# Bias table's spread over 128 rows moved behind the load of the turned state-space inputs

### Which function is being tuned?

```python
proj = h @ w_in[l]
ssm_u, ssm_z, q, k, v, attn_z, q_idx, k_idx, w_idx = jnp.split(proj, split_points, axis=-1)
y_ssm = s5_mixer(ssm_u, ...) * jax.nn.silu(ssm_z)
y_attn = dsa_mixer(q, k, v, q_idx, k_idx, w_idx, q_gain, k_gain, rel_bias) * jax.nn.silu(attn_z)
...
bias = rel_bias[t5_causal_bucket(jnp.maximum(dist, 0))]      # 32 buckets, 8 heads
logits = logits + jnp.transpose(bias, (0, 1, 3, 2))
...
y = y_ssm ++ y_attn;  x = x + gate * (y @ w_out[l])
```

### What was edited?

Three lines move within GpSimd's program. The spread of the bias table is issued behind the load of `ut` instead of ahead of the stores of u, and the wait for it stands directly before the load that reads the spread rows.

```diff
             pool.dma_start(ki[64:128, :], ki[0:64, :]).then_inc(ki_doubled, 16)
-            pool.wait_ge(w_high, 4)
-            pool.dma_start(bias_rows.ap(), bass.AP(bias_dram, 0, [[0, P], [1, HEADS * BIAS_LEN]])
-                           ).then_inc(bias_spread, 16)
-            pool.wait_ge(bias_spread, 16)
             pool.wait_ge(u_act, 4)
...
             pool.dma_start(ut[:, :, :].rearrange("p g k -> p (g k)"), u_dram.ap()).then_inc(ut_loaded, 16)
+            pool.dma_start(bias_rows.ap(), bass.AP(bias_dram, 0, [[0, P], [1, HEADS * BIAS_LEN]])
+                           ).then_inc(bias_spread, 16)
             pool.wait_ge(rel_used, 24)
...
             pool.wait_ge(y_psum, 4)
+            pool.wait_ge(bias_spread, 16)
             pool.dma_start(bias[:, :, :], bass.AP(
```

### What does the profiler show before the change?

The page is one execution under the profiler, slowest core; times in us unless marked ns, Lnnn a source line. Parts: engine busy times, 40 slices in busy tenths (PEclk is TensorE's granted clock), DMA queues, the critical chain, the costliest instruction groups (busy, mean ns, idle before and its releaser), DMA issues.

```text
span 672.9 us, 9789 instructions; the slowest of 8 cores (656.2 to 672.9 us)
## 1 busy us (share of the span) xinstructions
PE 630.9 (94%) x3845; PEld 422.2 (63%) x3845; DVE 367.9 (55%) x776; ACT 243.0 (36%) x422; POOL 23.0 (3%) x40
## 2 busy tenths in 40 slices
PE   6599959999999998989899999999999999999996
PEld 5478846678976775656688555555797784443321
DVE  4679987899989569988646246443131113110000
ACT  4334436557211744566834218433220020020001
POOL 0000013010200000000100000000000000000000
PEclk9699989999999899999989899898999988998889
DMA  8993883511643611100699488998696999999995
GB/s 230 305 311 121 137 222 67 177 64 65 83 92 148 251 62 63 63 28 36 214 307 348 142 319 256 330 350 290 218 279 242 312 345 323 340 335 307 341 328 192
DMA packets 36717, 145.43 MB, mean 216 GB/s; under 512 B 4920, under 2 KB 5512, under 8 KB 32048
## 3 DMA queue, kind: packets, MB, share of 16 engines
q1 hardware_dynamic: 33968, 133.91, 60.1%
q0 software_dynamic: 2704, 10.91, 7.9%
HBM read 142.14 MB, written 3.95 MB: 217 GB/s over the span
## 4 chain that ended last, share of the span: by engine, by line
PE 74%; DMA 12%; DVE 8%; ACT 3%; issue 2%; SPq 1%; DVEq 0%; ACTq 0%
PE bank L720 68%; DMA w_raw<-wstream 4%; DMA w_raw<-own_stream 3%; PE bank L1141 2%; DMA ada_a<-wstream 2%; DMA ada_b<-wstream 2%; PE bank L1151 1%; DVE w_lo L2374 1%; PE bank L1158 1%; DVE score L2243 1%; DVE sgb L2361 1%; DVE small L2242 1%; DMA gate_w<-wstream 1%; PE bank L896 1%; DVE y_lo L2003 1%
## 5 line engine op out<-in xcount | busy, mean ns | idle before, releaser
L720 PE MATMUL bank<-h_hi,w_hi 128*128 128x512 f32 (+1 forms) x176 | 71.2, 405 | 0.0
L720 PE MATMUL bank<-h_hi,w_lo 128*128 128x512 f32 (+1 forms) x176 | 67.7, 385 | 0.0
L720 PE MATMUL bank<-h_lo,w_hi 128*128 128x512 f32 (+1 forms) x176 | 67.7, 384 | 0.0
L720 PE MATMUL bank<-ring_r,own_x 128*64 128x512 f32 x176 | 42.3, 624 | 0.0
L720 PEld LDWEIGHTS bank<-h_hi,w_hi 128*128 128x128 f32 x176 | 33.6, 191 | 13.3 <-issue 7.9
L720 PEld LDWEIGHTS bank<-h_hi,w_lo 128*128 128x128 f32 x176 | 33.6, 191 | 6.1
L720 PE MATMUL bank<-y_hi,w_hi 128*128 128x512 f32 x80 | 34.6, 433 | 2.4 <-DVE y_lo L2003 2.4
L720 PEld LDWEIGHTS bank<-h_lo,w_hi 128*128 128x128 f32 x176 | 33.7, 191 | 5.1
L1978 DVE TENSOR_TENSOR w_lo<-w_raw,w_hi 128x2048 fp32r<-128x2048 f32 (+1 forms) x14 | 29.9, 2135 | 9.4 <-ACT w_hi L1398 8.8
L1398 ACT CAST w_hi<-w_raw 128x2048 fp32r<-128x2048 f32 (+1 forms) x17 | 30.6, 1800 | 10.5 <-DMA w_raw<-wstream 9.6
L720 PE MATMUL bank<-y_lo,w_hi 128*128 128x512 f32 x80 | 33.5, 418 | 0.0
(11 more groups left out here) (467 smaller groups left out, 1321.4 us busy)
## 6 DMA issues: line engine op xcount, KB each, us to landing
ring_r<-own_stream SPq DMA_DIRECT2D x84, 512.0 KB, 13.1
w_raw<-wstream SPq DMA_DIRECT2D x19, 1024.0 KB, 6.1
ring_x<-own_stream SPq DMA_DIRECT2D x24, 512.0 KB, 11.7
ring_h<-own_stream SPq DMA_DIRECT2D x24, 512.0 KB, 17.4
w_raw<-own_stream SPq DMA_DIRECT2D x18, 512.0 KB, 18.4
ada_a<-wstream SPq DMA_DIRECT2D x4, 1024.0 KB, 15.9
ada_b<-wstream SPq DMA_DIRECT2D x4, 1024.0 KB, 16.7
gate_w<-wstream SPq DMA_DIRECT2D x4, 1024.0 KB, 5.8
```

The source lines that it names most:

```text
L720: return pe.matmul(out, lhsT, rhs, start=start, stop=stop)
```

### What were the times without the change?

| what | value |
|---|---|
| median time of 3 runs | 669.09 us (668.32 to 672.03) |
| time of the profiled execution | 674.72 us |
| its span on the slowest core, core 7 | 672.9 us |
| spans of the eight cores | 656.2 to 672.9 us |
| TensorE busy on core 7 | 630.9 us, 94% |
| TensorE busy in 86 to 95, 95 to 104, 104 to 116 us | 5.00 of 9, 5.08 of 9, 12.00 of 12 us |
| granted TensorE clock in the same stretches | 0.98, 0.64, 1.00 of full speed |
| TensorE busy in 95 to 104 us on cores 0, 3 and 4 | 5.57, 6.56, 1.58 of 9 us |

### What was expected?

TensorE was taken to set the time, except for one hole. Removing 6.6 us of wait plus 1 to 1.5 us from the clock gives about 8 us, perhaps 1 us lost to a late landing: 662.0 us, range 657.5 to 666.5.

### Did it help?

Run time went down by 0.64%.

| | before | changed |
|---|---|---|
| median of 14 executions each | 669.25 us | 676.05 us |
| median of the compared ones of the changed kernel | | 664.50 us (six, 664.03 to 667.25) |
| ratio of the compared ones | | 0.9936, 95% interval 0.9917 to 0.9954 |

In some executions of every kernel a pair of cores or more runs at a granted clock near 0.94 or lower and ends some 9 us late or more (eight of the 14 of the changed kernel, two of the 14 of the kernel before); the ratios and the medians of compared executions leave these out, and the means over pairs leave out such pairs. By the compared executions the changed kernel is 0.64% faster: 0.0064 x 669.1 = 4.3 us, to about 664.8 us. The forecast was 662.0 us.

What follows compares the result with a forecast made beforehand.

Steps and rivals of the forecast that it cites:

- the chain runs over ScalarE's order: First q tile's split: ScalarE waits until 94.90 us, the copies stand behind it, so TensorE idles 7.10 us in the turning.
- the spread costs nearly nothing at its new place: Behind the load of ut, about 108 to 136 us: only the second k tile's load is hit; perhaps 1 us lost.
- about 8 us: Whole gain at the turning: 6.6 us of removed wait plus 1 to 1.5 us from full clock.
- The 6.6 us for the hole: Before the second batch of turning matmuls: of 7.10 us idle, about 0.5 remains for two copies out of PSUM.
- The 1 to 1.5 us for the turning at full clock: Stretch after the hole, granted clock 0.64: turning at full clock gives another 1 to 1.5 us.
- Everything behind it shifts along: After the turning: all later work, weight loads included, moves earlier with the gain of about 8 us.
- the 1 us set aside for a late landing: Second k tile: landing near 140 us against its split at about 139 us loses perhaps 1 us.
- cores with a small hole cap the gain: Cores with a smaller hole, such as core 0, gain less and may become the slowest; no size given.

### Why was the prediction right, and where it was off?

The cores end in pairs (0 and 1, 2 and 3 and so on), one of them several microseconds after its partner; the later ones set the time. Times below are counted from the start of a core's span. The turning is a series of small matmuls on the state-space matrices, between which ScalarE copies their results; the split of a weight tile is ScalarE's copy of its high part and VectorE's subtraction of its low part; the spread is the transfer that was moved, 128 rows of the bias table.

**Main cause.** The time fell by 0.64% (ratio 0.9936, about 4.3 us of 669) because a transfer of 2,560 KB no longer runs beside the load of the first q weight tile. Beside it, on core 7 of the first profile, that load took 27.2 us, ScalarE stood 9.59 us at the tile's split, the copies behind the split were late, and TensorE idled for 7.10 us in the turning. With the spread moved, the load took 6.5 us and the wait 0.57 us. With the spread left at its old place and cut to 9 of 128 rows, the wait fell to 0.57 us on all cores too, and the time to 0.995 of before (0.9928 to 0.9972). So the size of the transfer beside the tile was the cause and not GpSimd's order.

**That the chain runs over ScalarE's order** held. With the spread left in place and the split put behind the copies, the wait at the turning was 0.57 us as well. That kernel was no faster: on all eight cores the q matmuls then waited 3.11 us for the split, and the granted clock fell to about half behind that wait, which cost another 2.4 to 2.7 us.

**That the spread costs nearly nothing at its new place** held, and better than forecast (about 1 us). The second k tile, forecast to land near 140 us and to be split near 139 us, landed at 137.6 us on the slowest core and was split at 141.4 us; TensorE was busy for 33.53 of the 34 us from 116 to 150 us, with the whole spread and with 9 rows. From a load near 90 us to one near 151 us, a stretch that holds the whole spread, six cores took 60.3 to 60.4 us with it, and as long with 9 rows. By the ends of the later cores the whole spread gained 2.9 us over before and the one of 9 rows 3.7 us, each with a standard error of 0.4 to 0.5 us, which does not tell a price of 0.8 us from nothing.

**The size failed: "about 8 us", less 1 us for the new place, measured 4.3 us.** Of the forecast's terms:
- The 6.6 us for the hole were read from core 7 alone, one of the two longest waits of that profile (0.57 to 7.42 us over its cores, 5.7 us in the mean on the four that end later in their pairs). A second profile of the same kernel showed 0.78 to 7.29 us and 5.6 us on the later cores. So their wait fell by 5.0 us, not 6.6.
- The 1 to 1.5 us for the turning at full clock were there. On core 7 the granted clock was 0.64 of full speed in the 9 us behind the hole, and from the second batch of turning matmuls to the matmuls behind the turning it took 5.72 us, against 4.54 us at full clock. The later cores had 1.2 us of this in the mean.
- A new wait had been put at nothing. TensorE, no longer held up, comes to the q matmuls before VectorE has the low half of the q tile, and stands there for 0.94 to 1.00 us on the later cores of the changed kernel. On one of them the clock fell behind these waits (0.81 in 95 to 104 us) and took 1.5 us; why only there is not shown. So by 155 us the later cores had gained 4.9 us: 5.0 + 1.2 - 1.0 - 0.4.
- "Everything behind it shifts along" held for most, not for all. The later cores give back 1.9 us between 155 and 235 us. Without the hole the two cores of a pair are closer together, and so are their loads of the gate's weights: on one pair the later core needs 7.95 us from one such load to the next, its partner 6.07 us. With these loads cut to a quarter both need 6.0 us, and in this stretch the later cores need no longer than their partners (79.5 us each). The bytes of these loads are thus shown to matter; that it is the two cores' loads meeting is argued. It fits that the kernel with the split put later, whose pairs were under 3 us apart too, lost 2.8 us in the same stretch.

Two errors met here, and that is luck: the 1 us set aside for a late landing was not needed, and it about paid for the new wait, which was not foreseen.

The Trainium skill, "HBM Reference" (section "Specifications (TRN2)"), says that the two cores of a pair share the bandwidth of one memory domain, about 358 GB/s for each. The traces agree with that share: from 533 to 597 us, where the transfers were busy for 1.00 of the time, the cores 3 and 5 of the first profiles moved 326 to 334 GB/s each, before and after. The first of the gate loads took 4.8 to 4.9 us on the earlier and 5.7 to 6.1 us on the later cores of the pairs in the changed kernel.

**That cores with a small hole cap the gain** was the right warning, though in another way. The earlier cores of the pairs ended where they had (654.87 us before, 654.55 us after), so the gain is that of the later cores alone, who ended 8.0 us behind them and now end 5.4 us behind (executions on one chip; on the chip of the result the lag after is 6.6 us).

**What stays open** is the end of the kernel. With the small gate loads in both kernels the later cores of the changed one were 5.1 us ahead of the kernel before near 235 us and 2.9 us at the end. Whether the two cores of a pair slow each other there, as they do at the gate loads, was argued from their closeness and was not tried.

### What carries over to other kernels?

Before a gain is taken from one core's longest wait, read that wait on all cores: the time moves by what the cores that end last lose, and here their wait was 5.6 us in the mean and not 7.1. A large transfer that nobody needs soon belongs where the next needed load has slack: here the same 20 to 28 us of a tile's landing cost up to 7.4 us of TensorE at one place and nothing at the other. When a wait is taken out, look for the wait behind it: another engine's work, hidden so far, took 1.0 us back here. A wait that sets two neighbouring cores apart also keeps their transfers apart, and part of its removal can come back where they meet: here 1.9 us were lost again at the gate loads.

### What was not expected of the hardware?

In the first profile the first q tile (1,024 KB, 128 rows of 8 KB) ended within about 0.2 us of the spread (2,560 KB, 128 rows of 20 KB) on all eight cores, 20.2 to 27.5 us after its issue, although it has only 0.4 of the bytes. Both were served row by row at nearly the same rate: on core 7, from 70 to 92 us, 128 packets of 20 KB of the one and 120 of 8 KB of the other were moved. So a transfer of short rows beside one of long rows got the smaller share of the bytes. The Trainium skill, "DMA: Bandwidth & Descriptors" (section "Queues, rings and completion order"), says that a transfer engine takes turns between its queues by whole packets; these counts agree with that.

What a low clock cost depended here on what ran under it. Behind the hole of 7.10 us the clock was 0.64 of full speed for 9 us, but under it ran the turning, which waits for ScalarE's copies in between: on the later cores before it cost about 1.2 us. With the split put later the clock fell as low (0.64 on core 3 in the same 9 us) behind a wait of only 3.11 us, under the q matmuls, which follow each other without a gap, and cost 2.4 to 2.7 us.
